# A decoder layer on eight cores: idle-time matmuls for TensorE, half the bias rows, smaller last panels, a shorter root

**Trace summary.** The page is one execution under the profiler, slowest core; times in us unless marked ns, Lnnn a source line. Parts: engine busy times, 40 slices in busy tenths (PEclk is TensorE's granted clock), DMA queues, the critical chain, the costliest instruction groups (busy, mean ns, idle before and its releaser), DMA issues.

```text
span 574.9 us, 6168 instructions; the slowest of 8 cores (570.7 to 574.9 us)
## 1 busy us (share of the span) xinstructions
PE 474.4 (83%) x2616; PEld 241.0 (42%) x2616; DVE 110.2 (19%) x215; ACT 104.3 (18%) x227; POOL 66.1 (11%) x85
## 2 busy tenths in 40 slices
PE   3999999999999979999999966767767668666564
PEld 3777764454345354444334321212214435333332
DVE  3599815334410041000000000000000000000001
ACT  6455613162212211011111000000000010000000
POOL 2467821011000021000000000000000000000000
PEclk9999999999999998999999999999999999999998
DMA  8999999999999999899999999999999999999992
GB/s 257 332 334 337 296 343 330 343 341 347 339 340 321 341 340 346 269 325 345 339 347 339 341 325 339 336 343 345 341 339 341 331 345 341 344 333 344 331 329 100
DMA packets 27677, 188.27 MB, mean 327 GB/s; under 512 B 3278, under 2 KB 3455, under 8 KB 6402
## 3 DMA queue, kind: packets, MB, share of 16 engines
q1 hardware_dynamic: 27164, 186.53, 96.2%
q10 hardware_dynamic: 486, 1.35, 0.9%
HBM read 187.33 MB, written 0.54 MB: 327 GB/s over the span
## 4 chain that ended last, share of the span: by engine, by line
PE 49%; DMA 42%; DVE 6%; ACT 2%; issue 1%; POOL 0%; SPq 0%; DVEq 0%
PE bank L412 47%; DMA raw<-w_stream 41%; DVE ang L871 1%; DMA raw<-w_first 1%; DVE low L879 1%; DVE x_lo L871 1%; ACT c_rows L595 0%; PE bank L1331 0%; DVE own_x L910 0%; PE bank L1378 0%; PE bank L1248 0%; ACT sp L702 0%; DVE stats L871 0%; DVE kk L871 0%; POOL sp L562 0%
## 5 line engine op out<-in xcount | busy, mean ns | idle before, releaser
L412 PE MATMUL bank<-raw,x_g 128*64 128x512 f32 x704 | 162.8, 606 | 36.5 <-DMA raw<-w_stream 32.4
L412 PE MATMUL bank<-raw,hid 128*64 128x256 f32 x704 | 85.5, 385 | 44.8 <-DMA raw<-w_stream 44.7
L412 PEld LDWEIGHTS bank<-raw,x_g 128*64 128x64 f32 x704 | 48.2, 138 | 141.5 <-issue 94.4
L412 PEld LDWEIGHTS bank<-raw,hid 128*64 128x64 f32 x704 | 48.9, 136 | 80.3 <-DMA raw<-w_stream 45.5
L1126 DVE TENSOR_TENSOR gu<-bank,r_ffn 128x512 f32<-128x512 f32 x11 | 7.6, 692 | 203.4 <-PE bank L412 203.4
L412 PE MATMUL bank<-high,x_hi 128*128 128x512 f32 (+1 forms) x80 | 31.3, 392 | 9.4 <-DVE low L879 9.4
L569 POOL TENSOR_TENSOR hid<-gu,act_h 128x256 f32<-128x256 f32 x11 | 8.0, 726 | 216.8 <-ACT act_h L817 216.8
L412 PE MATMUL bank<-low,x_hi 128*128 128x512 f32 (+1 forms) x80 | 30.8, 385 | 0.0
L412 PE MATMUL bank<-high,x_lo 128*128 128x512 f32 (+1 forms) x80 | 30.6, 382 | 0.0
L412 PE MATMUL bank<-raw,mix 128*64 128x512 f32 x128 | 29.5, 599 | 0.5 <-ACT mix L594 0.5
L594 ACT ACTIVATE g_rows<-bank 128x512 f32<-128x512 f32 x11 | 6.6, 597 | 104.7 <-PE bank L412 104.7
(11 more groups left out here) (225 smaller groups left out, 444.4 us busy)
## 6 DMA issues: line engine op xcount, KB each, us to landing
raw<-w_stream SPq DMA_DIRECT2D x166, 1024.0 KB, 31.4
raw<-w_first SPq DMA_DIRECT2D x7, 832.0 KB, 22.6
x_raw<-x_t SPq DMA_DIRECT2D x7, 512.0 KB, 20.7
raw<-w_stream SPq DMA_DIRECT2D x2, 512.0 KB, 30.8
sp<-band_row ACTq DMA_DIRECT2D x2, 496.0 KB, 12.4
raw<-w_first SPq DMA_DIRECT2D x2, 416.0 KB, 6.1
x_raw<-x_t SPq DMA_DIRECT2D x2, 256.0 KB, 4.5
y_t<-yg SPq DMA_DIRECT2D x1, 256.0 KB, 2.3
```

Of the source, the lines that this page charges most:

```text
L412: return nc.tensor.matmul(out_, lhs, rhs, start=first, stop=last)
```

**Starting point.**

| | before |
|---|---|
| time, median of 3 runs | 574.79 us (574.51 to 575.04) |
| profiled execution, its own time | 576.73 us |
| its span on the slowest core | 574.9 us (other cores 570.7 and up) |
| TensorE busy (PE) | 474.4 us, 83% |
| VectorE (DVE), ScalarE (ACT), GpSimd (POOL) busy | 19%, 18%, 11% |
| moved by DMA | 188.27 MB, mean 327 GB/s |
| chain that ended last | PE 49%, DMA 42%, DVE 6%, ACT 2% |

**Computes.**

```python
h = rms_norm(x, g_mix_pre)
c_q, c_kv, k_r, sq, sk, sv = jnp.split(h @ w_in, split_idx, axis=-1)
...
s = jnp.where(valid, s + bias, NEG_INF)          # sliding window, bias by distance
...
mix = jnp.concatenate([out_a, out_b], axis=-1) @ w_o
x = x + rms_norm(mix, g_mix_post)
h = rms_norm(x, g_ffn_pre)
ff = (jax.nn.silu(h @ w_gate) * (h @ w_up)) @ w_down
x = x + rms_norm(ff, g_ffn_post)
```

**Modification.** Eleven matmuls of ones are issued on TensorE ahead of the first step, and six between the sum of squares and the feed-forward. Step 0 multiplies all high weights first and waits for the low ones behind them. The bias copy from HBM covers 32 rows per half instead of 64; ScalarE makes the other 32 by a copy shifted by 32 columns. The sum over rows is four wide matmuls and a reduction on VectorE instead of sixteen narrow ones, and VectorE makes all four quarters of `x1` where GpSimd made two. The last panel but one is loaded in two pieces and the last in four. The final root's Newton step has the half of the mean made ahead.

```diff
...
 BAND = 256
-RUN = (S_HEADS // 2 - 1) * BAND + KEYS
+SHIFT = 32
+RUN = (S_HEADS // 2 - 1) * BAND + KEYS + SHIFT
 MAGIC = 12582912.0
...
 X_SEMS = 4
+PIECES = (((0, 2), (2, 2)), ((0, 1), (1, 1), (2, 1), (3, 1)))
 PITCH = P + 8
+BETWEEN = 6
+EARLY = 11
...
         y_sum = cols(4)
-        y_m, y_root, y_y, y_a, y_r = (cols(1) for _ in range(5))
+        y_m, y_root, y_y, y_a, y_r, y_half = (cols(1) for _ in range(6))
         a_max, a_neg, a_tot, a_rec = (cols(PAIRS) for _ in range(4))
...
         sp_flat = sb("sp", A + 72, [P, S_PAIRS * BAND])
-        sp_ = sp_flat[:, :].rearrange("p (s n) -> p s n", s=S_PAIRS)[:, :, 0:KEYS]
+        sp_wide = sp_flat[:, :].rearrange("p (s n) -> p s n", s=S_PAIRS)
+        sp_ = sp_wide[:, :, 0:KEYS]
...
         w_in = [sem(f"w_in{i}") for i in range(S_QA + 1)]
-        tail_in, gain_in = sem("tail_in"), sem("gain_in")
+        tail_in = {(N_ALL - 2 + i, c): sem(f"tail_in{i}{c}") for i in range(2) for c, _ in PIECES[i] if c}
+        gain_in = sem("gain_in")
         x_second, w_second = sem("x_second"), sem("w_second")
...
             "cq_taken cq_folded cq_scaled cq_squared cq_sum cq_mean_made cq_root_made",
-            "zeroed bias_masked scales sq_taken sq_folded sq_made",
+            "zeroed bias_shifted bias_masked scales sq_taken sq_folded sq_made",
             "q_taken q_folded qn_made own_gained",
...
-            "out_copied out_folded out_gained out_squared out_sum out_mean out_root norm_made",
-            "x1_gained x1_gained_pool x1_squared",
+            "out_copied out_folded out_gained out_squared out_sum out_mean out_root",
+            "x1_gained x1_squared",
...
                     sync.wait_ge(E["oa_mm"], KL)
-                if n == N_ALL - 1:
-                    for half in range(2):
-                        columns = slice(1024 * half, 1024 * half + 1024)
+                if n >= N_ALL - 2:
+                    for c, width in PIECES[n - N_ALL + 2]:
+                        columns = slice(512 * c, 512 * (c + width))
                         sync.dma_start(raw[PLACE[n]][:, columns], w_stream[stream_no(n), 0:P, columns]
-                                       ).then_inc((w_in[PLACE[n]], tail_in)[half], 16)
+                                       ).then_inc(tail_in[n, c] if c else w_in[PLACE[n]], 16)
                 elif n == 0:
...
             pool.wait_ge(bias_in, 32)
+            pool.wait_ge(E["bias_shifted"], 2)
             pool.wait_ge(E["mask_made"], 1)
...
                                         ALU.mult).then_inc(E["hid_made"], 1)
-
-            def quarter(c):
-                return slice(4 * c, 4 * c + 4)
-
-
-            pool.wait_ge(E["norm_made"], 1)
-            pool.wait_ge(E["out_gained"], 4)
-            for c in (2, 3):
-                link(nc.gpsimd.tensor_tensor(mg[:, quarter(c), :], mg[:, quarter(c), :],
-                                             r_post[:, :].unsqueeze(1).broadcast_to([P, 4, T]), ALU.mult))
-                link(nc.gpsimd.tensor_tensor(x1[:, quarter(c), :], mg[:, quarter(c), :], x_own[:, quarter(c), :],
-                                             ALU.add))
-                nc.gpsimd.tensor_tensor(x1_g[:, quarter(c), :], x1[:, quarter(c), :],
-                                        small[:, G_FPRE + 4 * c:G_FPRE + 4 * c + 4].unsqueeze(2)
-                                        .broadcast_to([P, 4, T]), ALU.mult).then_inc(E["x1_gained_pool"], 1)
...
                     for h in range(2):
-                        act.dma_start(sp_flat[T * h:T * h + T, 0:RUN],
+                        act.dma_start(sp_flat[T * h:T * h + SHIFT, 0:RUN],
                                       bass.AP(tensor=band_row.tensor, offset=h * S_PAIRS * BAND,
-                                              ap=[[1, T], [1, RUN]])).then_inc(bias_in, 16)
+                                              ap=[[1, SHIFT], [1, RUN]])).then_inc(bias_in, 16)
+                if k >= 14:
+
+                    h = k - 14
+                    act.wait_ge(bias_in, 32)
+                    copy(sp_[T * h + SHIFT:T * h + T, :, :], sp_wide[T * h:T * h + SHIFT, :, SHIFT:SHIFT + KEYS]
+                         ).then_inc(E["bias_shifted"], 1)
...
             nc.scalar.activation(n_root[:, :], n_m[:, :], ACT.Sqrt).then_inc(E["out_root"], 1)
-            act.wait_ge(E["x1_gained"], 2)
-            act.wait_ge(E["x1_gained_pool"], 2)
+            act.wait_ge(E["x1_gained"], 4)
             squares(x1[:, :, :], m_sq[:, :, :], E["x1_squared"])
...
             gained(mg[:, 12:16, :], folded(1), G_POST, 12, 4).then_inc(E["out_gained"], 1)
+
+            def token_mean():
+
+                link(nc.vector.tensor_reduce(n_m[:, :], bank[3][:, 0:4 * T].rearrange("p (k t) -> p t k", k=4),
+                                             axis=AX.X, op=ALU.add))
+                ts(n_m[:, :], n_m[:, :], 1.0 / D, EPS, ALU.mult, ALU.add).then_inc(E["out_mean"], 1)
+
             dve.wait_ge(E["out_sum"], 1)
-            ts(n_m[:, :], bank[3][:, 0:T], 1.0 / D, EPS, ALU.mult, ALU.add).then_inc(E["out_mean"], 1)
+            token_mean()
             dve.wait_ge(E["out_root"], 1)
-            inverse_root(n_m[:, :], n_root[:, :], n_y[:, :], n_a[:, :], r_post[:, :]).then_inc(E["norm_made"], 1)
-            dve.wait_ge(E["norm_made"], 1)
+            link(inverse_root(n_m[:, :], n_root[:, :], n_y[:, :], n_a[:, :], r_post[:, :]))
             dve.wait_ge(E["out_gained"], 4)
...
-            x1_quarter(0)
-            x1_quarter(1)
+            for c in range(4):
+                x1_quarter(c)
...
                         dve.wait_ge(E["out_sum"], 2)
-                        ts(n_m[:, :], bank[3][:, 0:T], 1.0 / D, EPS, ALU.mult, ALU.add).then_inc(E["out_mean"], 1)
+                        token_mean()
                     if fg == 0 and i == 5:
...
             ts(y_m, bank[5][:, 0:1], 1.0 / D, EPS, ALU.mult, ALU.add).then_inc(E["y_mean"], 1)
+            dve.wait_ge(E["y_mean"], 1)
+            link(ts(y_half, y_m, -0.5, None, ALU.mult))
             dve.wait_ge(E["y_root"], 1)
-            link(inverse_root(y_m, y_root, y_y, y_a, y_r))
+            link(nc.vector.reciprocal(y_y, y_root))
+            link(stt(y_a, y_y, y_y, y_half, ALU.mult, ALU.mult))
+            link(stt(y_r, y_a, 1.5, y_y, ALU.add, ALU.mult))
             dve.wait_ge(E["y_gained"], 4)
...
                 for c in range(4):
-                    if c == 2 and n == N_ALL - 1:
-                        pe.wait_ge(tail_in, 16)
                     h = c % 2
...
+
+            pe.wait_ge(E["ones_made"], 3)
+            for _ in range(EARLY):
+
+                mm(bank[7][:, 0:2 * P], ones, ones.unsqueeze(1).broadcast_to([P, 2, P]), True, True)
...
                 pe.wait_ge(E["x_low"], k + 1)
-                pe.wait_ge(w_lo, k + 1)
-                for t in range(KT):
-                    x = [xp[:, k, P * t:P * t + P] for xp in (x_hi, x_lo)]
-                    three(bank[t][:, :], x, ckv, first, last)
-                    if t == 0:
-                        three(bank[5][:, 0:256], x, skv, first, last)
+                if k == 0:
+
+                    outs = [(bank[5][:, 0:256], 0, skv)] + [(bank[t][:, :], t, ckv) for t in range(KT)]
+                    pe.wait_ge(w_hi, 1)
+                    for dst, t, w in outs:
+                        mm(dst, x_hi[:, 0, P * t:P * t + P], w[0], True, False)
+                        mm(dst, x_lo[:, 0, P * t:P * t + P], w[0], False, False)
+                    pe.wait_ge(w_lo, 1)
+                    for dst, t, w in outs:
+                        mm(dst, x_hi[:, 0, P * t:P * t + P], w[1], False, False)
+                else:
+                    pe.wait_ge(w_lo, k + 1)
+                    for t in range(KT):
+                        x = [xp[:, k, P * t:P * t + P] for xp in (x_hi, x_lo)]
+                        three(bank[t][:, :], x, ckv, False, last)
+                        if t == 0:
+                            three(bank[5][:, 0:256], x, skv, False, last)
                 for i, xp in enumerate((x_hi, x_lo)):
...
-                    pe.wait_ge(E["ones_made"], 2)
                     pe.wait_ge(E["pos_made"], 1)
...
-            def sum_over_rows(dst, src, g):
-
-                for k in range(4 * g, 4 * g + 4):
-                    last = mm(dst, ones, src[:, k, :], k == 0, k == KD - 1)
-                return last
+            def sum_over_rows(g):
+
+                return mm(bank[3][:, 0:4 * T], ones, m_sq[:, 4 * g:4 * g + 4, :].rearrange("p k t -> p (k t)"),
+                          g == 0, g == 3)
...
                     pe.wait_ge(E["out_squared"], i - 13)
-                    sum_over_rows(bank[3][:, 0:T], m_sq, i - 14)
+                    sum_over_rows(i - 14)
             o_fold(3)
             pe.wait_ge(E["out_squared"], 3)
-            sum_over_rows(bank[3][:, 0:T], m_sq, 2)
+            sum_over_rows(2)
             pe.wait_ge(E["out_squared"], 4)
-            sum_over_rows(bank[3][:, 0:T], m_sq, 3).then_inc(E["out_sum"], 1)
```

(12 more changed lines are left out.)

**Effect.** The edit saved 0.79% of the run time.

| | before | changed |
|---|---|---|
| time, median | 574.82 us | 570.19 us |
| ratio of changed to before | | 0.9921, 95% interval 0.9909 to 0.9932 |
| profiled execution, its own time | 576.73 us | 569.95 us |
| its span, slowest core | 574.9 us | 567.9 us |

The change makes the kernel 0.8% faster, about 4.5 us by the ratio. The profiled execution of before is 1.9 us longer than that kernel's median, so the 6.8 us between the two profiled executions overstate the gain.

What follows compares the result with a forecast made beforehand. The prediction took the stream of weight panels to set the end, held up earlier by a late TensorE. Stream 4.3 us, last panels 0.7 us and root 0.2 us sum to 5.2 us, giving 569.6 us, range 566.5 to 573.0.

Steps and rivals of the forecast that it cites:

- the stream's lost time is what TensorE's lead buys back: Weight stream around 230 to 245 us: it loses about 3.5 us where TensorE lags and frees panel buffers late.
- the matmuls in idle time return 4.3 us to TensorE: First products and after the norm: early matmuls return about 2 us, those in the gap about 2.3 us, together 4.3 us.
- the stream's gain is capped at 4.3 us because TensorE has no more to give: Weight stream: full gain needs 3.5 + 1.5 us from TensorE; 4.3 us is at hand, so 4.3 us remain.
- half of the bias rows saves 1.5 us: Bias rows, 2 x 496 KB: half is 0.5 MB less to move, 1.5 us at 340 GB/s.
- the tail gives 0.7 us for the smaller last pieces and 0.2 us for the root: Kernel end: two fewer matmuls behind the last landing and an earlier split panel, 0.7 us; a root step, 0.2 us.
- The strongest objection: Kernel start: early matmuls stay slow past 9 us, delaying first products; stream refills slower: 575.5 us; chance of slower 0.05.

**Why the prediction was right on the time and wrong on who earned it.**

The forecast was 569.6 us, a gain of 5.2 us; measured were 570.2 us and, by the ratio, 4.5 us.

**Main cause.** The stream of weight panels sets the end, and before it was held up because TensorE, late after the attention and the norm, freed panel buffers late: over the eight cores it ran at 310 GB/s from 225 to 255 us, where it can run at 340, a loss of 2.7 us. The changed kernel runs there at 336 GB/s. Making TensorE early and nothing else, by either of two unrelated parts of the change, took 2.5 and 2.6 us off (ratios 0.9957 and 0.9955 to before). The smaller bias copy gave about 1.5 us more, and only together with an early TensorE: put into the kernel before by itself it gave nothing (1.0001), and taken out of the changed kernel it cost 1.4 us (0.9945 for 0.9921). The smaller last pieces add about 0.6 us by the traces. 2.6, 1.5 and 0.6 us make 4.7 us; the measured 4.5 us is uncertain by 0.7 us.

**Step: the stream's lost time is what TensorE's lead buys back.** Right, and shown as above. Its size was forecast at 3.5 us and measures 2.7 us. The forecast read one core of one execution, the slowest, and that core lost 30 x (1 - 299/340) = 3.6 us; the eight cores lose from 1.4 to 3.6 us. One of the two stretches that it named as lost behind TensorE, 240 to 245 us at 290 GB/s, has a DMA share of 1.00: there the DMA engines were slow and not idle. Over 225 to 255 us idle engines make about 1.5 of the 2.7 us. Both kinds of loss go when TensorE is early; why busy engines were slower is not shown.

**Step: the matmuls in idle time return 4.3 us to TensorE.** Right in size: added to the kernel before with the reordered first step, they brought the end of the second gate and up group, the measure of TensorE's lead here, forward by 4.6 us. Taken out of the changed kernel they cost 3.8 us of its lead: 2.0 us for the matmuls ahead of the first step and 1.8 us for those in the gap, where 2 and 2.3 us were forecast. But the step named them as the whole supply, and that failed. It passed over the other part of the change in the same place, the sums over rows in four wide matmuls and all quarters on VectorE. That part alone gives a lead of 4.1 us. On one core, with this part alone and before, the end of the first sum takes 1.34 us for 1.95, the gap 3.78 us for 4.16, the first four panels behind it, part of them at half the clock, 8.49 us for 9.81, and the second sum 1.99 us for 3.79. The changed kernel therefore leads by 9.1 us where, as an estimate, 2.7 + 1.5 = 4.2 us are needed. With both kinds of idle-time matmuls taken out it is as fast (0.9908, against 0.9921 with them): in this kernel they are spare.

**Step: the stream's gain is capped at 4.3 us because TensorE has no more to give.** The rule is right, as the bias copy alone shows; the cap did not bind. The forecast's 4.3 us for this item came near the 4.2 us found only because two errors met: a loss taken too large by 0.8 us, and a cap that cut the sum by 0.7 us.

**Step: half of the bias rows saves 1.5 us.** Right within what the runs can tell: with all rows read again the kernel took 1.4 us more than the changed one, uncertain by 1.0 us, and 1.6 to 2.1 us more than three kernels on the same chip that had half of them: the changed one without its idle-time matmuls, without the early ones alone, and with the last panels as before. The step priced the bytes alone. It left out that the stream runs at 312 to 316 GB/s while all rows are read back, at 60 to 80 us, and at 328 to 330 GB/s with half of them, another 0.9 us.

**Step: the tail gives 0.7 us for the smaller last pieces and 0.2 us for the root.** Too large by the traces, and too small to be seen in the time. From the landing of the last piece to the start of the last square the cores of the changed kernel take 0.74 us, and 1.30 us on average with the last panels loaded as before: 0.56 us of the 0.7. The kernel with the last panels as before was not slower (0.9912, interval 0.9896 to 0.9928). The root is read from the chain of waits, from the last square to the last scaling, before:

```profile
568.60 0.48 ACT y_junk L851 x2
...
570.76 0.75 DVE yg L871
```

and changed:

```profile
561.82 0.48 ACT y_junk L848 x2
...
563.91 0.75 DVE yg L868
```

The distance is 2.16 us before and 2.09 us after, 0.07 us less. One small VectorE step of four is gone, but the half of the mean is made between the mean and the root's reciprocal, which starts 0.30 us behind the root's start where it was 0.24 us (563.26 behind 562.96; 569.98 behind 569.74).

**The strongest objection** was that the early matmuls delay the first products and that the stream refills at a lower rate. Neither happened: the early matmuls had ended by 8.9 us on every core, on the mean core TensorE was ahead, not behind, and the rate late in the stream, at 400 to 450 us, was 338 GB/s where it had been 340.

What stays open: the wide sums and the quarters on VectorE were only run together. The reordered first step was neither run alone nor taken out alone; the changed kernel without idle-time matmuls leads by 5.3 us and the wide sums and quarters alone by 4.1, so up to about 1.2 us of lead may be its work.

**What to carry to other kernels.**

When a stream of loads sets the end, a faster compute engine pays only up to the time that the stream loses behind it; measure that loss as rate times duration over all cores, and add up every part of a change that feeds it before crediting one. Bytes saved ahead of such a wait are waited away until the consumer is early enough, so the two belong together: here 1.5 us of bytes were worth nothing alone. What is beyond the need, as seventeen matmuls here, can be left out.

**What the hardware showed that was not expected.**

TensorE went slow again after a shorter rest than the norm's gap of 4.16 us. On core 2 of the changed kernel the early matmuls ended near 7.9 us and the first real one came after 1.98 us of idle time; it began at full rate, and soon the granted clock fell to 0.50, the lower of its two levels (1.2 of 2.4 GHz). On the seven other cores the idle time was at most 1.72 us (core 0) and the clock stayed at 1.00. Windows of core 2:

```profile
10.00:12.00 2.00, 2.00 (x9) 1.65 (x10) 1.85 (x5) 2.00 (x6) 0.00 (x0) 0.83 1.08 357
12.00:14.00 2.00, 2.00 (x7) 1.62 (x6) 1.26 (x3) 1.20 (x3) 1.88 (x3) 0.50 0.91 292
```

and four of its matmuls, 0.23 us apart and then 0.43 us:

```profile
10.45 0.40 PE L418 MATMUL bank<-high,x_lo 128*128 128x512 f32 x1
10.68 0.39 PE L418 MATMUL bank<-high,x_hi 128*128 128x512 f32 x1
...
11.84 0.63 PE L418 MATMUL bank<-high,x_hi 128*128 128x512 f32 x1
12.27 0.63 PE L418 MATMUL bank<-high,x_lo 128*128 128x512 f32 x1
```

At the start of the kernel before, the records are as slow, 12 in 4 us, though the granted clock is shown as 1.00: there the row of the clock cannot be read alone.

Five of the six VectorE steps on quarters of 128 x 256 took 0.83 us while GpSimd made the other quarters, and steps of this kind took 0.42 us once VectorE made all four (the sixth, begun just before GpSimd's first, took 0.43 us), as in these two rows of the timeline of VectorE, first of the kernel before, then with the wide sums and the quarters alone:

```profile
213.62 0.83 DVE L1088 TENSOR_TENSOR x_g<-x,small 128x256 f32<-128x256 f32 x1
```

```profile
211.06 0.42 DVE L1072 TENSOR_TENSOR x_g<-x,small 128x256 f32<-128x256 f32 x1
```

So splitting the work between the two engines had nearly halved VectorE's speed in these steps. The Trainium skill, in the page "GPSIMD Engine Reference", section "1. Specifications", says that GpSimd shares its SBUF interfaces with VectorE and that VectorE steps with two SBUF inputs contend with it; the trace agrees, with 0.83 us against 0.42 us.

The narrow second sum takes 3.79 us for 32 records, 0.118 us each for 64 columns, while the wide one takes 1.99 us for 8 records of 256 columns, 0.25 us each: a quarter of the columns costs nearly half of the time. In the narrow sum, on core 1 of the kernel before, the 32 loads of the stationary operand run nearly without a stop, for 3.65 of the 3.79 us; in the wide sum the 8 loads take 1.59 of the 1.99 us. From one narrow load to the next that is 0.114 us, though a load's own record is 0.19 us long, as the records overlap. The Trainium skill, in the page "TensorE: Matmul & The Clock Gate", section "LDWEIGHTS (loading the stationary operand)", gives a load of the stationary operand a time of its columns over 1.2, which for 128 columns makes an estimate of 107 ns. The 0.114 us from load to load lies close to it and the record of 0.19 us does not. It looks as if the loads and not the 64 columns set the pace; no run here varied the one without the other.
